# Eight-core two-layer streaming encoder: loads at the start in order of use, the norms of later token groups behind the last query chunks, and the next stage's first norm spread over two gate groups

**Profile.** How to read it: one execution, slowest core, us unless ns; L and a number is a source line. 1 busy time by engine, 2 the same in 40 slices (tenths; PEclk the granted TensorE clock), 3 DMA queues, 4 the chain that set the end, 5 groups by cost and what they waited for, 6 DMA issues and landing times.

```text
span 2290.8 us, 34824 instructions; the slowest of 8 cores (2276.8 to 2290.8 us)
## 1 busy us (share of the span) xinstructions
PE 2022.7 (88%) x11984; PEld 1031.4 (45%) x11984; DVE 866.0 (38%) x1751; ACT 768.9 (34%) x1603; POOL 78.5 (3%) x150
## 2 busy tenths in 40 slices
PE   0788999989999999984887799998894999999998
PEld 0354444436554444431454455443562554455444
DVE  0444331264562242153343244116543651243226
ACT  1575330163322332022575433004431322332013
POOL 0000000000000000001000000000000000000000
PEclk9999999999999999997799999999897999999999
DMA  9230433325334533357130143321443234334212
GB/s 174 86 56 13 81 74 65 65 36 100 73 66 78 92 74 74 65 130 158 34 63 1 38 74 59 62 51 28 73 74 82 46 56 78 76 60 74 49 35 84
DMA packets 39231, 157.96 MB, mean 69 GB/s; under 512 B 6280, under 2 KB 10760, under 8 KB 28552
## 3 DMA queue, kind: packets, MB, share of 16 engines
q0 software_dynamic: 22784, 129.15, 31.3%
q1 hardware_dynamic: 16280, 26.60, 3.8%
HBM read 273.86 MB, written 11.80 MB: 125 GB/s over the span
## 4 chain that ended last, share of the span: by engine, by line
PE 78%; DVE 6%; ACT 5%; DMA 4%; issue 4%; SPq 0%; ACTq 0%; DVEq 0%
PE pb L834 20%; PE pb L844 19%; PE pb L868 8%; PE pb L898 7%; PE pb L876 7%; PE pb L860 4%; DMA hT<-xT 3%; PE pb L825 3%; PE pb L725 3%; DVE nT L1069 2%; ACT sq L910 2%; PE pb L711 2%; DMA gvs<-arena 1%; PE pb L754 1%; PE pb L762 1%
## 5 line engine op out<-in xcount | busy, mean ns | idle before, releaser
L844 PE MATMUL pb<-arena,wr 128*128 128x512 bf16 (+1 forms) x2560 | 481.7, 347 | 0.0
L834 PE MATMUL pb<-nT,wr 128*128 128x512 bf16 (+1 forms) x2560 | 471.5, 347 | 0.2
L834 PEld LDWEIGHTS pb<-nT,wr 128*128 128x128 bf16 x2560 | 229.1, 98 | 241.7 <-issue 0.7
L844 PEld LDWEIGHTS pb<-arena,wr 128*128 128x128 bf16 x2560 | 228.8, 98 | 242.2 <-issue 0.2
L910 ACT ACTIVATE sq<-hT 128x512 bf16<-128x512 f32 (+1 forms) x232 | 128.1, 556 | 519.0 <-DVE hT L1146 428.8
L1135 DVE TENSOR_TENSOR arena<-ad 128x512 bf16<-128x512 f32 x320 | 190.0, 610 | 290.6 <-ACT ad L1006 290.6
L1006 ACT ACTIVATE ad<-pb 128x512 f32<-128x512 f32 x320 | 163.8, 532 | 304.0 <-PE pb L834 302.1
L876 PE MATMUL pb<-nT,wr 128*128 128x512 bf16 (+1 forms) x960 | 196.4, 352 | 9.9 <-ACT arena L1032 9.5
L711 PE MATMUL pb<-sq,ones_d 128*128 128x512 bf16 (+1 forms) x248 | 89.4, 365 | 116.8 <-ACT sq L910 116.5
L898 PE MATMUL pb<-arena,wr 128*128 128x512 bf16 (+1 forms) x960 | 185.4, 351 | 2.2 <-DVE tp L1192 2.2
L1144 DVE TENSOR_TENSOR tp<-pb,rstd 128x512 f32<-128x512 f32 (+1 forms) x80 | 48.9, 611 | 361.8 <-PE pb L844 361.6
(11 more groups left out here) (111 smaller groups left out, 1589.8 us busy)
## 6 DMA issues: line engine op xcount, KB each, us to landing
wr<-w POOLq DMA_DIRECT2D x64, 1024.0 KB, 8.8
wr<-w_v POOLq DMA_DIRECT2D x16, 768.0 KB, 8.3
wr<-w_u POOLq DMA_DIRECT2D x16, 768.0 KB, 7.3
wr<-w_x POOLq DMA_DIRECT2D x16, 768.0 KB, 7.4
hT<-xT SPq DMA_DIRECT2D x32, 256.0 KB, 25.4
wr<-w_g POOLq DMA_DIRECT2D x8, 1024.0 KB, 8.6
yT<-hT SPq DMA_DIRECT2D x32, 256.0 KB, 2.1
wr<-w_q POOLq DMA_DIRECT2D x4, 1024.0 KB, 16.1
```

The lines of the kernel that those rows point to most:

```text
L834: ins = pe.matmul(out[:, 0:n], w[:, kc, f % 4 * 128:(f % 4 + 1) * 128], nT[:, kc, t0:t0 + n], start=(kc == 0), stop=(kc == 7))
L844: ins = pe.matmul(out[:, 0:n], w[:, f, :], hid[:, f, t0:t0 + n], start=(f == 0), stop=(f == 31))
```

**Timings so far.**

| what | before |
|---|---|
| time, median of 3 runs | 2284.09 us (2283.33 to 2286.31) |
| the profiled execution's own time | 2291.87 us |
| its span (core 1, the slowest) | 2290.8 us |
| spans of the eight cores in it | 2276.8 to 2290.8 us |
| TensorE busy | 2022.7 us, 88% of the span |
| VectorE busy | 866.0 us, 38% |
| ScalarE busy | 768.9 us, 34% |
| mean granted TensorE clock, core 1 | 0.965 |

**Task.**

```python
for i in range(DEPTH):                       # DEPTH = 2
    n = rms_norm(h, g_mix[i])
    if i % N_MIXERS == 0:
        y, nk, nv = attention_mixer(n, ...)  # q, k, v = n @ w_qkv; rms_norm(q), rms_norm(k)
    else:
        y, vr = gmlp_mixer(n, ...)
    h = h + y
    n = rms_norm(h, g_ffn[i])
    h = h + jnp.square(jax.nn.relu(n @ ffn_w1[i])) @ ffn_w2[i]
    gate = jax.nn.sigmoid(rms_norm(h, g_ple[i]) @ ple_w_gate[i])
    h = h + gate * (p[i] @ ple_w_proj[i])
```

**Modification.** Four edits, three in the order of steps and one in the order of loads. No arithmetic is added or taken away, and no transfer either.

1. **Loads at the start.** POOL waits for the first four chunks of x before it issues `wkv`, `wq0` and `wq1`. The bias follows, and then it waits for all eight chunks of group 1 before it issues `wo0`, `wo1`, the MLP block and `pT`. SP waits for `wq0` before the halo's x, for `wq1` before the chunks of group 1, and for all of these before the tables.
2. **Start of stage 0.** The halo's norm is merged with the projections up to the fourth query chunk. The norm of group 1 goes step by step with query chunks 4 to 7 and with the halo's projections. Before, half of the halo's norm and all of the norm of group 1 stood behind the last query chunk.
3. **Start of stage 1.** Nine pieces (keys, values and three query chunks) run with no norm between them. The norms of groups 1 and 2 follow in threes behind query chunks 3 to 7.
4. **End of stage 0.** The next norm of group 0 is spread over gates 4 to 15 (both groups): one square behind each of gates 4 to 11, its matmul two gates later, `rs` behind gate 14, four `ap` there and four behind gate 15.

```diff
-    out += merged((qkv_bundles(st, 0, 512), 65536 + 8192), (rest_norm_bundles(st), 9500 * (ng - 1)))
+    norms = rest_norm_bundles(st)
+    qkv = qkv_bundles(st, 0, 512)
     if st == 0:
-        out += flat(qkv_bundles(0, "h", 128, halo=True))
+        out += merged((qkv[:10], 32768), (norms[:9], 8192))
+        qkv = qkv[10:] + qkv_bundles(0, "h", 128, halo=True)
+        out += flat(b for pair in zip(qkv, norms[9:], strict=True) for b in pair)
+    else:
+        out += flat(qkv[:9])
+        for i in range(6):
+            out += flat(qkv[9 + i:10 + i] + norms[3 * i:3 * i + 3])
...
+    gates = []
     for gi in range(ng):
         bundles, wait = ple_bundles(st, 1, gi, grp[gi][1], wait)
-        if not last and gi == 1:
-            pre = [([("sq", 1, "n0", 0, c)] + ([("nm", 1, "n0", 0, c - 1)] if c else []), 1500) for c in range(8)]
-            pre.append(([("nm", 1, "n0", 0, 7)] + norm_tail(1, "n0", 0), 1500))
-            out += merged((bundles, 41000), (pre, 24000))
-        else:
-            out += flat(bundles)
-    return out
+        gates += [list(steps) for steps, _ in bundles]
+    if not last:
+        for c in range(8):
+            gates[4 + c].append(("sq", 1, "n0", 0, c))
+            gates[6 + c].append(("nm", 1, "n0", 0, c))
+        gates[14].append(("rs", 1, "n0", 0))
+        for c in range(8):
+            gates[14 + c // 4].append(("ap", 1, "n0", 0, c))
+    return out + [s for steps in gates for s in steps]
...
+            if i == 0:
+                for c in range(4):
+                    pool.wait_ge(xl[0][c], 16)
+            if i == 3:
+                pool.dma_start(out=bias4[:], in_=cbias).then_inc(bl, 16)
+                for c in range(8):
+                    pool.wait_ge(xl[1][c], 16)
             pool.dma_start(out=wview(name, st, a, f), in_=src).then_inc(wl[i % NWB], 16)
             if i == NWB - 1:
-                pool.dma_start(out=bias4[:], in_=cbias).then_inc(bl, 16)
                 load_p(0, 0)
...
+        sp.wait_ge(wl[WIDX["wq0", 0]], 16)
         sp.dma_start(out=hTh, in_=xhT).then_inc(hhl, 16)
+        sp.wait_ge(wl[WIDX["wq1", 0]], 16)
         for c in range(8):
             load_x(0, 1, c)
+        for c in range(8):
+            sp.wait_ge(xl[1][c], 16)
```

**Estimate beforehand.** TensorE's waits at the start and at the stage boundary, mostly for late x, were all there was to win: 2291.87 less 37 (start) and 27 (boundary) gives 2228 profiled, 7.8 less for the median: 2221 us, range 2208 to 2238.

**Effect.** Faster: a run takes 2.3% less time than it did.

| what | before | after |
|---|---|---|
| time, median of three runs | 2284.09 us | 2233.86 us |
| profiled execution: own time | 2291.87 us | 2234.15 us |
| its spans, eight cores | 2276.8 to 2290.8 us | 2228.9 to 2233.1 us |
| mean of the eight spans | 2282.3 us | 2230.7 us |
| TensorE busy, slowest core | 2022.7 us, 88% | 2005.5 us, 90% |

The changed kernel takes 0.9772 of the time before, interval 0.9756 to 0.9788: 50 to 52 us less. In some executions of either kernel one die ran at a visibly lower clock for its whole length; these are left out of every number here.

What follows compares the result with a forecast made beforehand.

Steps and rivals of the forecast that it cites:

- (c): Start: halo issued at 24 us lands at 33, its rest following at full speed once POOL's queue ends about 32.
- (i): Boundary: first key bank emptied to first score matmul, same instructions in another order, takes 37 us, ending at 1094.3.
- rival B: Start: gates serialise loads, each costing a full landing; halo at about 43, time 2231 us; chance 0.08.
- (a): Start: x alone at 350 GB/s, 0.75 us per chunk, so the first four chunks land by 7.5 us.
- (b): Start: a weight block lands in 8.8 us, further ones 6.7 each; wkv at 17.3, wq0 at 24.
- (d): Start: the halo's landing sets the first head norm's Ln, 33.7 instead of 65.65 us; 32 us gained.
- (e): Start: group 1's norm among query chunks; last query square to key projection 15 instead of 20.7 us, net 5.
- (f) to (h): Boundary: gates end at 1044.2, first key projection at 1052.8, first key bank emptied at 1057.3, 29.6 us earlier.
- (k): Boundary: whether x of group 1 arrives in time; 1.5 us added for a late chunk, boundary 28 on core 1.
- C: Start: blocks come faster, 3.0 us each at 350 GB/s; halo at 21, start gain 49, 2209 us; chance 0.07.
- D: Start: slower than before; gain lost one for one with the halo's landing, zero at 96 us; chance 0.02.
- E: Start: x alone no faster than against POOL; fourth chunk at 28, halo at 53, 2241 us; chance 0.03.

Runs made afterwards that it cites:

- second gate free: Changed kernel without POOL's wait for the eight x chunks of group 1; 2234.1 to 2236.9 us, ratio 0.9788.
- third later: Changed kernel with the third norm step of each piece in stage 1 moved behind the next piece's small matmul; 2235.7 to 2237.1 us.
- halo free: Changed kernel without SP's wait for wq0 ahead of the halo's x; 2221.0 to 2223.1 us, ratio 0.9721.
- loads only: Kernel before with only the load edit (waits of POOL and SP), all orders of steps as before; 2259.08 us, ratio 0.9874.
- first gate free: Changed kernel without POOL's wait for four chunks of x ahead of the key and query blocks; 2241.56 us, ratio 0.9816.
- rs at gate 13: Changed kernel with the next norm's rs behind gate 13 and its eight ap behind gates 13, 14, 15 (3, 3, 2); 2237.5 to 2241.7 us, ratio 0.9797.

**Why the prediction was right, and where it was not.**

The sign, the two places and most of the mechanisms came out as worked out; a reason in (c) and the step (i) did not. The gain was 50 us and not 63. The time lies in the range of 8 in 10 (2208 to 2238), but outside the 2212 to 2226 that the forecast's own 0.66 stood for, and nearest to rival B's 2231, which has another cause. By the means of the cores the start is short by 37 - 30.0 = 7.0 us and the boundary by 27 - 21.2 = 5.8. The sum also has a slip: 2291.87 - 37 - 27 less 7.8 is 2220, not 2221.

- **(a) x first: rate mis-sized.** The fourth chunk was squared at 10.51, not 7.5. The queues moved 230 GB/s at x alone. The 350 GB/s had been read from a stretch in which SP's loads of x ran beside its stores of gate outputs; why loads alone at the start are slower stays open. Everything behind it slipped by 3 to 3.5 us.
- **(b) Blocks: right.** From POOL's issue at 10.98 to SP's halo at 28.53, two blocks took 17.5 us; the forecast had 9.8 + 6.7 = 16.5. The Trainium skill ("DMA: Bandwidth & Descriptors", "Anatomy of one DMA — SWDGE (gpsimd) path") led to an estimate of 4.4 us for one; the trace doesn't bear that out for these converting loads, whose first took 9.9 us from issue to landing here (core 4) and the median block of the page 9.5.
- **(c), (d) The halo decides: mechanism right, size off.** It took about 9 us, as forecast. On core 4 its first square came at 37.7 instead of 33, the Ln at 37.94 instead of 33.7: 27.7 us gained and not 32. In the means it is 26.0 at the square, and the loads alone moved the first MLP matmul by 26.7. The bound of 38 was near: 37.6 in the mean, 38.5 on core 1. The reason given for those 9 us was wrong: they were to need the end of POOL's queue, yet with POOL's queue kept full (second gate free) the halo took 9.6 us and its square moved by 0.5 us only.
- **(e) Order of stage 0: 3.3 (4.0 alone) instead of 5.** The key projection of group 1 was to end near 77 and ended at 84.80 on core 4. Of these 7.8 us, 4.2 are the late Ln. Another 1.6 are the query chunks: from that Ln to the last query square it took 68.02 - 37.94 = 30.1 us, and before it 93.25 - 65.65 = 27.6, to which the forecast added 0.9. The rest is the tail, 84.80 - 68.02 = 16.8 instead of 15, where ScalarE's work up to the first `ap` took 10.7 and not 9. Start in all 30.0 instead of 37, just below the lower bound of 31.
- **(f) to (h) Gates, `ap`, first key bank: right.** No norm matmul waited in the gates, and the bank was emptied 57.7 us after the first gate, where the forecast had 1057.3 - 1000.7 = 56.6. The waits for `ap` are 2.26 and 1.48 us.
- **(i) "The same work in the same 37 us": missed.** It took 40.4. In the new order TensorE's `nm` wait 10.4 us for squares that stand just ahead of them, and two squares of 512 wait for a buffer. The clock doesn't explain it: in quarters of that stretch it was 1.00, 1.00, 0.83 and 0.97, and before 0.66, 1.00, 0.74 and 0.74. How the 3.4 us divide between the two waits is not shown; moving the third square ("third later") brought back 2.1. Not x but these were late: **(k)** had 1.5 us for a late chunk, and no square waited for x.
- **The slowest core.** 27 was taken for the maximum from core 1's 28. Core 1 itself won 25.1, but in the mean it was 21.2, for the other cores had waited less for x, 20.9 us in the mean of the eight against 23.4 on core 1.
- **2291.87 to the median: missed.** The 7.8 us between the profiled execution and the median were carried over. Before, the slowest core of that execution stood 8.5 us above the mean of its cores; after, it is 2.4, and the profiled execution is the median (2234.15 and 2233.86). Against the forecast of 2228 for such an execution the miss is 6 us, and the other 7 come from this subtraction. This is a second way to divide the same 13 us and not to be added to the 7.0 and 5.8 above: those are means of the cores, this is the slowest.

Of the rivals, A (x of group 1 last) didn't happen. B had the start's gates cost more than forecast, by slow blocks; the halo was late by half of what B assumed, but by the slower x. C fell with the two blocks in 17.5 us. D's chain is the real one, and its statement that the gain is lost one for one with the halo's landing is shown by two kernels: halo free has its square 11.4 earlier and 11 us less time, loads only has it 26.0 earlier and the first MLP matmul 26.7. In the third, first gate free, that square is 7.1 later and the time 7.7 more, but there it waited for x of group 0 and not for the halo. E would have had the fourth chunk at 28.

What the prediction didn't ask is whether the halo needs its wait at all. It rated the change against the order of before and not against the best order of the same loads, and so 11 us in reach were not seen.

**What to carry to other kernels.**

Put a gate in a load queue only ahead of the traffic that really starves what is needed first: here the wait ahead of the weight blocks was worth 7.7 us, the one behind three of them nothing that shows, and the one ahead of the halo cost 11. (SP's wait for `wq1` was not tried alone.) Follow the chain of landings and try each gate alone. In a list that all engines follow in order, put steps whose data come late behind the steps that don't need them, and count what the new order holds at once and where one engine's step stands directly behind the other's that feeds it. And do not carry the distance between one execution and the median across a change that removes what spreads the cores.

**What was not expected of the hardware.**

**Large rows against a full POOL queue.** Before, x with rows of 2 KB moved 256 KB per 7.3 us beside POOL's queue, 36 GB/s. The halo with rows of 4 KB took about 9.6 us for 512 KB beside a queue as full (second gate free), 55 GB/s: 1.5 times as much. POOL's packets took 85.1% of the 16 engines' time from 12 to 50 us before (core 1), and 86.0% while the halo came (core 0). The Trainium skill ("DMA: Bandwidth & Descriptors", "Queues, rings and completion order") has the engines take turns by packets. An estimate by it, with rows twice as long, is up to twice the bytes; the trace goes that way, not all of it.

**The attention's length goes with the granted clock.** In the changed kernel's profile this stretch takes 176.2 to 176.5 us on five cores and 181.4 or 181.5 on three, with the same instructions. Busy time by stretch of 10 us from each core's first score matmul, core 0 (181.4) and core 1 (176.2):

```profile
core 0: us, PE busy (x) PEld busy (x) DVE busy (x) ACT busy (x) POOL busy (x), PEclk, DMA share, GB/s
...
1073.74:1083.74 10.00, 7.97 (x68) 5.78 (x66) 3.29 (x9) 5.34 (x15) 0.00 (x0) 0.83 0.01 3
...
1133.74:1143.74 10.00, 8.01 (x48) 4.50 (x47) 1.37 (x4) 4.37 (x13) 0.00 (x0) 0.69 0.01 2
```

```profile
core 1: us, PE busy (x) PEld busy (x) DVE busy (x) ACT busy (x) POOL busy (x), PEclk, DMA share, GB/s
...
1077.36:1087.36 10.00, 7.98 (x83) 5.55 (x81) 3.90 (x12) 5.86 (x16) 0.00 (x0) 1.00 0.05 16
...
1137.36:1147.36 10.00, 6.16 (x67) 3.98 (x68) 2.21 (x7) 7.11 (x20) 0.00 (x0) 1.00 0.01 2
```

In these stretches the clock is granted at 0.83 and 0.69 on the one core and in full on the other, so part of the same matmuls ran at 1.2 GHz and not 2.4. Core 1 has low stretches too, further on (0.79 to 0.87); over the first 175 us of the attention its clock is 0.95 and core 0's is 0.92. The same holds for all eight cores of the thirteen executions in the table: at a clock of 0.96 over these 175 us the attention takes 174.8 to 175.1 us, at 0.95 175.8 to 176.8, at 0.92 179.3 to 181.9.

In the profiled execution of "third later" every core had 0.92 and took 179.9 us or more; in the repeat of the changed kernel none took more than 177.8. So the 2.1 us gained ahead of the attention were lost behind it. With "rs at gate 13" every core took 179.3 us or more, and six of them had the lower clock before the attention already. What makes a core take the one or the other stayed open: no run here changes that alone. Two things were not tried: a fourth buffer for the squares, and `nm` a round behind its squares in stage 1, as the change has it in the gates (two gates later, where nothing waits).
